# The down matrices of the experts on ScalarE's DMA queue

### What is the reference?

```python
def hier_moe(h, wg, bg, we, be, w_gu, w_down):
    t = h.reshape(-1, D)                                   # 256 tokens x 1024
    coarse = jax.nn.softmax((t @ wg + bg).astype(jnp.float32), axis=-1)
    grp = jnp.argmax(coarse, axis=-1)                      # one of 4 groups
    ...
    top_p, top_i = lax.top_k(jax.nn.softmax(fine, axis=-1), TOP_K_INNER)   # 2 of its 8 experts
    w = p_grp * top_p / jnp.sum(top_p, axis=-1, keepdims=True)
    ...
    def expert(acc, inp):                                  # 32 experts
        wgu, wd, g = inp                                   # 1024x1024, 512x1024
        a, u = jnp.split(t @ wgu, 2, axis=-1)
        y = (jax.nn.silu(a) * u) @ wd
        return acc + g[:, None].astype(y.dtype) * y, None
    out, _ = lax.scan(expert, jnp.zeros_like(t), (w_gu, w_down, gates.T))

def reference(x, ...):
    h = x
    for layer in range(2):
        if layer < 1:
            h = h + hgrn2_mixer(rmsnorm(h, ...), ...)      # layer 0: gated linear attention
        else:
            k_sh, v_sh = shared_kv(h, kv_norm_g, w_kv)
            h = h + diff_attention(rmsnorm(h, ...), k_sh, v_sh, ...)   # layer 1
        h = h + hier_moe(rmsnorm(h, ffn_norm_g[layer]), ...)
    return rmsnorm(h, final_norm_g)
```

### What was edited?

SyncE no longer issues the down matrix of experts 3 to 31 of a layer. ScalarE issues it in its own queue, in its step of expert e for expert e + 3, right after `take_y`, which has waited for `down` of expert e. The first nine units of a layer and all gate/up units stay on SyncE's queue.

```diff
--- before.py
+++ after.py
@@ -414,16 +414,16 @@
                     for s_, v_ in first_waits.get(u, ()):
                         sp.wait_ge(s_, v_)
                     expert_unit(l, u // 3, u // 3, u % 3)
-                freed = (ss.up_half, ss.up_done, ss.down_done)
+                freed = (ss.up_half, ss.up_done)
                 sp.wait_ge(slots_ready, l + 1)
                 most = sp.value_load(busiest_i[0:1, 0:1], min_val=0, max_val=S)
                 with sp.Fori(0, NE // 3 - 1) as g:
                     for j in range(3):
-                        for i in range(3):
+                        for i in range(2):
                             sp.wait_ge(freed[i], g * 3 + (j + 1))
                             expert_unit(l, g * 3 + (3 + j), j, i)
                 for e in range(NE - NE % 3, NE):
-                    for i in range(3):
+                    for i in range(2):
                         sp.wait_ge(freed[i], e - 2)
                         expert_unit(l, e, e % 3, i)
                 if l == 1:
@@ -1272,10 +1272,16 @@
                 silu(1)
                 take_gather(1, 1, 0)
 
-                def step(j6, e, third, last=False, next1=True, next2=True):
+                def next_down(j6, e):
+                    s = unit_slot(l, j6, 2)
+                    act.dma_start(ring[:, s, :].rearrange("p (e n) -> p e n", e=1), unit_source(l, e, 2)).then_inc(landed[s], 16)
+
+                def step(j6, e, third, last=False, next1=True, next2=True, next3=True):
                     if next1:
                         take_gather(1 - (j6 // 3) % 2, third + 1, j6 % 3 + 1)
                     take_y(e + 1)
+                    if next3:
+                        next_down(j6, e + 3)
                     if not last:
                         silu(e + 2)
                     if j6 % 3 == 2 and next2:
@@ -1285,7 +1291,7 @@
                     for j6 in range(6):
                         step(j6, it * 6 + j6, it * 2 + j6 // 3)
                 for e in range(24, NE):
-                    step(e % 6, e, e // 3, last=(e == NE - 1), next1=(e // 3 < 10), next2=(e // 3 < 9))
+                    step(e % 6, e, e // 3, last=(e == NE - 1), next1=(e // 3 < 10), next2=(e // 3 < 9), next3=(e + 3 < NE))
                 with act.If(most > CAP):
                     with act.Fori(0, ROUNDS - 1) as r:
                         with act.Fori(0, NE) as e:
```

### What did one profiled run look like?

One profiled execution on the slowest core, in us unless ns is written; L12 is line 12 of the kernel. 1 busy time (PEld: TensorE's weight loads), 2 busy tenths in 40 slices (PEclk: granted clock), 3 DMA queues, 4 the chain that ended last, 5 costly groups with the idle time before them and its releaser, 6 DMA issues.

```text
span 1217.9 us, 22451 instructions
## 1 busy us (share of the span) xinstructions
PE 1002.1 (82%) x9809; PEld 669.9 (55%) x9809; DVE 273.3 (22%) x563; ACT 244.0 (20%) x574; POOL 94.6 (8%) x250
## 2 busy tenths in 40 slices
PE   7999999997777877777669999999778778767775
PEld 6978656664444544444339977666344444434432
DVE  3577522110000000000027864111000000000001
ACT  3554121110000110000017752211001010000001
POOL 1020201000000000000010011100000000000000
PEclk9989798998898888999989999899888888898988
DMA  9624757999999999999998448799999999999996
GB/s 344 191 71 184 299 193 273 429 427 429 427 429 429 427 428 429 429 426 427 427 407 306 158 166 329 273 427 428 428 428 428 429 429 428 429 427 428 427 426 275
DMA packets 50636, 444.36 MB, mean 365 GB/s; under 512 B 8794, under 2 KB 8980, under 8 KB 26004
## 3 DMA queue, kind: packets, MB, share of 16 engines
q1 hardware_dynamic: 50580, 443.54, 87.9%
HBM read 442.48 MB, written 1.05 MB: 364 GB/s over the span
## 4 chain that ended last, share of the span: by engine, by line
DMA 55%; PE 39%; DVE 3%; ACT 2%; issue 1%; POOL 0%; SPq 0%; POOLq 0%; ACTq 0%; DVEq 0%
DMA ring<-in_expert_w_gu_dram 44%; PE PS L645 13%; DMA ring<-in_expert_w_down_dram 10%; PE PS L812 8%; PE PS L788 5%; PE PS L827 3%; PE PS L587 2%; PE PS L839 2%; PE PS L678 1%; PE PS L736 1%; PE PS L601 1%; PE PS L745 1%; DVE ring L367 0%; DVE ring_rounded L1449 0%; PE PS L717 0%
## 5 line engine op out<-in xcount | busy, mean ns | idle before, releaser
L812 PE MATMUL PS<-ring,WK 128*32 128x256 f32 x4096 | 294.1, 440 | 164.5 <-DMA ring<-in_expert_w_gu_dram 164.4
L812 PEld LDWEIGHTS PS<-ring,WK 128*32 128x32 f32 x4096 | 139.8, 124 | 304.3 <-DMA ring<-in_expert_w_gu_dram 197.3
L788 PE MATMUL PS<-WK,XN 128*128 128x96 f32 x704 | 180.5, 404 | 10.5 <-ACT WK L1256 8.9
L788 PEld LDWEIGHTS PS<-WK,XN 128*128 128x128 f32 x704 | 170.8, 327 | 24.1 <-ACT WK L1256 13.6
L1620 DVE TENSOR_TENSOR WK<-WK,PS 128x128 f32<-128x128 f32 x64 | 18.4, 288 | 714.1 <-ACT WK L1262 714.1
L827 PE MATMUL PS<-ring,WK 128*32 128x256 f32 x2048 | 137.2, 413 | 2.9 <-DMA ring<-in_expert_w_down_dram 2.9
L503 POOL TENSOR_TENSOR WK<-WK 128x96 f32<-128x96 f32 x176 | 54.6, 347 | 698.0 <-PE PS L819 681.3
L839 PE MATMUL PS<-XT,WK 32*128 32x256 f32 x1024 | 100.6, 465 | 6.7 <-ACT XT L1266 1.0
L1256 ACT ACTIVATE WK<-PS,ffn_gain 128x96 f32<-128x96 f32 x176 | 50.3, 337 | 270.8 <-PE PS L788 270.8
L1262 ACT ACTIVATE WK<-PS 128x128 f32<-128x128 f32 x64 | 17.7, 277 | 419.0 <-PE PS L812 419.0
L827 PEld LDWEIGHTS PS<-ring,WK 128*32 128x32 f32 x2048 | 64.2, 117 | 50.1 <-issue 12.7
(11 more groups left out here) (227 smaller groups left out, 730.2 us busy)
## 6 DMA issues: line engine op xcount, KB each, us to landing
ring<-in_expert_w_gu_dram SPq DMA_DIRECT2D x128, 2048.0 KB, 40.5
ring<-in_expert_w_down_dram SPq DMA_DIRECT2D x64, 2048.0 KB, 38.7
ring<-in_a_w_in_dram SPq DMA_DIRECT2D x8, 2048.0 KB, 15.4
ring<-in_w_kv_dram SPq DMA_DIRECT2D x4, 2048.0 KB, 21.0
ring<-in_a_w_out_dram SPq DMA_DIRECT2D x2, 2048.0 KB, 7.8
ring<-in_b_w_q_dram SPq DMA_DIRECT2D x2, 2048.0 KB, 30.9
ring<-in_b_w_out_dram SPq DMA_DIRECT2D x2, 2048.0 KB, 7.9
H<-in_x_dram SPq DMA_DIRECT2D x2, 512.0 KB, 4.1
```

Of the source, the lines that this page charges most:

```text
L788: last = mm(PS[:, bank, j * width:(j + 1) * width], rows_of(t, k), pd[:, t], start=(t == 0), stop=(t == TB - 1))
L812: last = mm(PS[CAP * q:CAP * (q + 1), B_GU, 0:2 * FL].rearrange("p (a f) -> p a f", a=2), xe(k), cw[:, :, q, :], start=(k == 0), stop=(k = ...
```

### How fast was the old version?

| | |
|---|---|
| median of 3 runs | 1218.99 us (1216.44 to 1223.77) |
| the profiled execution's own time | 1219.67 us |
| its span | 1217.9 us |
| TensorE matmul busy | 1002.1 us (82%) |
| VectorE, ScalarE, GpSimd busy | 273.3, 244.0, 94.6 us |
| bytes read from HBM | 442.48 MB, 364 GB/s over the span |
| the one DMA queue of the loads (q1) | 87.9% of the 16 engines' span |

### What did the forecast say?

The prediction took the DMA engines, at 428 GB/s, to bound the expert stages. It added a later `down` at both layer ends, 1219.0 + 2 * 3.1 = 1225.2 us, and predicted 1225 us, range 1217 to 1238.

### What happened to the run time?

Slower: a run takes 0.61% more time than it did.

| | before | changed |
|---|---|---|
| median | 1219.12 us (1216.44 to 1223.77, 4 runs) | 1226.80 us (1225.56 to 1227.89, 4 runs) |
| ratio of changed to before | | 1.0061, 95% interval 1.0036 to 1.0086 |
| the profiled execution's own time, span | 1219.67, 1217.9 us | 1227.14, 1225.3 us |

The kernel became 7.7 us slower. A later set of runs of the same pair gave 1.0064 (1.0038 to 1.0089). A ratio is worked out from the fast runs and not from the two medians, so where the two differ by some us both are given.

What follows compares the result with a forecast made beforehand.

Steps and rivals of the forecast that it cites:

- The bound: Expert stages: DMA engines fully busy at 428 GB/s bound them, so the stages should stay at the same rate.
- The order of landing: End of a layer: down matrices run ahead, so the last expert's second gate/up half lands last, not its down matrix.
- The reason given: Two queues served in turn: the down queue, holding at most three units, gets more than its third of the rate.
- Both layers pay: The loss at the kernel's end also occurs at the end of layer 0, where layer 1's mixer waits: 2 * 3.1 us.
- The size per layer, 3.1 us: End of each layer: `up` begins at the last landing, about 1205.97 in layer 1, and `down` 3.1 us later.
- The way to "not slower": Expert stages: two queues hide transfer changes, rate up 0.7%, returning 6.5 us, giving 1218.7; chances: faster 0.10, within 0.5% 0.40.
- a loss by interleaving: Expert stages: two interleaved streams could lose time, of the same kind as the 0.7% gain it stands against; no separate chance.

### Why the time came out as forecast, and which term was too small

The kernel became 7.7 us slower (ratio 1.0061, 1.0036 to 1.0086) for one cause: with the down matrices on a queue of their own, the last expert's down matrix lands early, and the last unit of a layer to land is a gate/up half. Behind that half stands a chain of work on TensorE, here called the tail: `up`, the `combine` of the expert before and the turn of the gates. It takes 3.7 to 5.4 us before `down` can start, where before `down` itself waited for the last transfer and the chain ran during it. It is paid at the end of both layers. With only the last down matrix of each layer put back on SyncE's queue the kernel took 1217.59 us against 1219.54 of the kernel before (0.9967 to 1.0003). With one queue throughout and only the last expert's three loads reordered, down first, it took 1226.78 us against 1219.54 (1.0055 to 1.0110).

- The bound was right. The forecast said that the expert stages are bound by the DMA engines and keep their rate of 428 GB/s. They did: from the first `down` of a layer to its last landing all profiles, with one queue and with two, show 423.6 to 424.1 us. This is also what the Trainium skill says in DMA: Bandwidth & Descriptors, section "Issuing engines are not separate DMA queues": transfers issued from different engines run on the same 16 DMA engines and interleave, and only the issuer's own time is saved. The equal stage lengths agree. Here the issuer's time was worth nothing.
- The order of landing was right. The forecast said that the down matrices run ahead. They land 14.4 us after their issue instead of 38.7, the last of them 13 to 18 us before the last gate/up half (both layer ends of two profiles). The reason given, that their queue gets more than its third of the rate, is not what the traces show: from 820 to 1180 us it took 34.5% of the engines and carried 52.8 of 154.1 MB, its third. A down matrix is ahead since it is alone in its queue and lands within one expert's time of 14.7 us, two experts before it is used, while a gate/up half stands behind the others of its queue and takes 39.1 us.
- Both layers pay, as forecast. With the down matrix put back in layer 1 alone the kernel stayed 5.0 us (0.40%) above the kernel before; with one queue and the new order in layer 1 alone it was 5.1 us (0.42%) above, 6.2 us by the medians. The intervals (0.20 to 0.60% and 0.25 to 0.59%) show that each layer costs something; how the loss divides they leave open.
- The size per layer, 3.1 us, was too small. It was read from the activations: `up` starts at 1201.10, they are transposed at 1204.13, which is 3.03 us. That is not what lets `down` start. Between `up` and `down` TensorE has the `combine` of the expert before and the turn of the gates, in that order. At the end of the changed kernel the activations were transposed at 1212.20 + 0.41 = 1212.61, and `down` began at 1213.37, right behind the turn. At the upper clock level the chain takes 3.68 us (626.50 to 630.18 at the end of layer 0). Nearly the same, 1204.41 + 0.44 - 1201.10 = 3.75 us, could have been read from the trace of the kernel before, where these two rows stand between `up` at 1201.10 and `down`:

```profile
1202.96 1.52 PE L839 MATMUL PS<-XT,WK 32*128 32x256 f32 x16
1204.41 0.44 PE L819 MATMUL PS<-ident,WK 128*128 128x128 f32 x2
```

- Where TensorE runs the chain wholly or partly at its lower clock level, it takes 5.2 to 5.4 us. That happened in four of the eight layer ends profiled with the new order (granted clock 0.51 to 0.71 during `up`, against 1.00), in three of five with two queues and one of three with one; these are too few to tell whether the second queue has a part in it.
- The forecast took the chain at the upper clock level without saying so. With the old order a slow chain is hidden: in the kernel with one queue that keeps the old order in layer 0, one of 5.1 us ran there during the 4.9 us of the last transfer. Behind the last transfer the low clock costs its full 1.5 to 1.7 us more. The eight tails with the new order average 4.5 us, so two make 8.9 us, within the interval of 4.4 to 10.5 us.
- That 1225.2 us came within 1.6 us of the 1226.8 measured is partly luck. In the first pair of profiles the two tails make 9.0 us; the span grew by only 7.4 us, because the changed kernel's first `down` came 2.7 us earlier and the stretch between the stages took 1.1 us more. Both stretches vary by more than that between two profiles of the same changed kernel.
- The way to "not slower", a rate higher by 0.7% with two queues, did not open, nor did a loss by interleaving. Its price of 6.5 us was too high as well: it counted all 192 units, while the first nine of each layer are loaded during its mixer. The two streams measure 847 us together, and 0.7% of that is 5.9 us. The mean granted clock of TensorE in the stages fell from 0.90 to about 0.87, but with the last down matrices put back it was about as low (0.87 and 0.88) and the time was that of the kernel before: the DMA engines set the pace, not TensorE.

What stays open is how the loss divides between the layers and what spreads the single runs. With the last down matrix put back in both layers the kernel was 7.0 us faster by the medians than with it put back in layer 1 only. By the means of the ten runs of each it was 6.1 us, with a 95% interval of 4.0 to 8.2 us, so one tail of up to 5.4 us is not excluded. The spread of single runs is of that size: with nothing changed ahead of it, the first `down` began at 202.9 to 209.5 us in the seven profiles. With one queue and the last down matrix first, three of seven runs took some 6 us more than the other four, and none of the three was profiled.

### What carries over to other kernels?

In this stage, which the transfers bound, a second queue gave no rate; it changed the order in which things land. What matters is then what stands behind the last landing: let the unit with the least work behind it land last, and keep the final loads of a stage in one queue if others run beside it. To size such a tail, follow the in-order engine through everything that it has queued between the released instruction and the one that matters, and take it at both clock levels.

### What did the runs show of the hardware?

- Two queues with work shared the engines about evenly: in the window from 300 to 310 us of the changed kernel, q1 took 50.8% and q10 50.5% of the 16 engines. The fastest down matrix took 9.5 us, about twice the 4.9 us of a unit at the full 428 GB/s. The Trainium skill says in DMA: Bandwidth & Descriptors, section "Queues, rings and completion order", that each engine takes its queues in turn; these shares agree. The median of 14.4 us is longer than 9.5, and part of it passes before any packet moves: of the matrix issued at 1151.60 none moved until 1154. From 1156 to 1164 q10 then took 53.2% and q1 47.6%.
- The waits of `up` for a gate/up half went from 77 (164.4 us together, longest 3.0) to 56 (183.0 us, longest 7.9) while the stages kept their length. Here a slower stream for one kind of unit shows as longer and fewer waits, not as lost time.
- An issue of a 2 MB load on ScalarE took 0.34 us, 58 times, and the profile shows nothing that waited for it.
